# A load and two groups of squares moved in the first block of an eight-core trunk kernel

## The diff under test

The rotary rows of block 0 are issued ahead of the last two loads of shift weights. The squares of block 1's tokens (norm1(1)) stand ahead of the pooling-input products in the plan and not behind them. The squares of block 2's tokens (norm2(2)), with GpSimd's send, wait and read-back and the load of block 3's tokens, stand behind block 0's query products and not ahead of its last two gate products.

```diff
@@ make_plan
                 stage("foldu", slot=True, p=p)
+            norm1(1)
         for p in range(2):
             stage("u", {"u": 1}, slot=True, p=p, fold_sl=spots("foldu", 4), **B)
         u_sl = spots("u", 2 * N_BLOCKS)
         if b == 0:
-            norm1(1)
             stage("loadT", **block(2))
...
-        if b + 2 < N_BLOCKS:
+        if 0 < b and b + 2 < N_BLOCKS:
             norm2(b + 2)
...
             stage("q", {"q": 1}, slot=True, p=p, qt_sl=spots("qt", 1), fold_sl=spots("foldq", 1), **B)
+        if b == 0:
+            norm2(2)
         stage("store1", {"st": 1}, sa_sl=spots("gate", 4)[:2], q_sl=spots("q", 3), p_sl=p_sl, sq_end=sq_end[N_BLOCKS - 1] if b == N_BLOCKS - 2 else 0, **B)
@@ sync_program
                         e.dma_start(out=ada_d[m - 1], in_=w_ada0b[m - 1]).then_inc(adad_in[m - 1], 16)
+                    e.dma_start(out=ropeK[:], in_=rope_k[0:512].rearrange("(t p) c -> p t c", p=128)).then_inc(ropeK_in, 16)
                     for u in range(2):
                         e.dma_start(out=ada_d[3][:, u], in_=w_ada0b[3, :, u]).then_inc(adad_in[3 + u], 16)
...
                     e.dma_start(out=W_pef[:], in_=w_qpe[:]).then_inc(pef_in, 16)
-                    e.dma_start(out=ropeK[:], in_=rope_k[0:512].rearrange("(t p) c -> p t c", p=128)).then_inc(ropeK_in, 16)
                     e.dma_start(out=ropeT[:], in_=rope_t[:, :, 0:512]).then_inc(ropeT_in, 16)
```

## The computation

```python
shift, scale, gate = jnp.split(jax.nn.silu(cond) @ w_ada[l] + b_ada[l], 3, axis=-1)
h = rmsnorm(x, norm_pre[l]) * (1 + scale) + shift
q_lat, kv_lat, k_pe, gate_a, pool_in, gate_b = jnp.split(h @ w_in, SPLITS_AB, axis=-1)
q = (rmsnorm(q_lat, q_norm) @ w_uq).reshape(B, T, MLA_HEADS, QK_NOPE + QK_ROPE)
ckv = rmsnorm(kv_lat, kv_norm)
keys_pe = jnp.concatenate([axial_rope(k_pe, rows), ctx_kpe], axis=1)
o_a = mla_attend(q_nope, axial_rope(q_pe, rows), k_nope, keys_pe, v)
o_b = multiscale_pool(pool_in, w_pool, pool_scale)
x = x + gate * rmsnorm(mixed @ w_out, norm_post[l])
...
h = rmsnorm(x, norm_pre[1]) * (1 + scale) + shift      # odd layer: chunked gMLP
```

## Baseline

| | value |
|---|---|
| median of 3 runs | 1842.31 us (1839.97 to 1842.69) |
| the profiled execution's own time, its span | 1841.74 us, 1840.7 us |
| spans of the 8 cores | 1833.1 to 1840.7 us, granted clock 0.993 to 0.996 |
| PE busy | 1780.1 us, 97% of the span |
| ACT, DVE, POOL busy | 1005.9, 925.9, 261.9 us |
| chain that ended last | PE 80%, DVE 6%, DMA 5%, POOL 3%, issue 3%, ACT 2% |

### Its profile

The page is one execution under the profiler, slowest core; times in us unless marked ns, Lnnn a source line. Parts: engine busy times, 40 slices in busy tenths (PEclk is TensorE's granted clock), DMA queues, the critical chain, the costliest instruction groups (busy, mean ns, idle before and its releaser), DMA issues.

```text
span 1840.7 us, 34752 instructions; the slowest of 8 cores (1833.1 to 1840.7 us)
## 1 busy us (share of the span) xinstructions
PE 1780.1 (97%) x12659; PEld 924.5 (50%) x12659; DVE 925.9 (50%) x1494; ACT 1005.9 (55%) x1411; POOL 261.9 (14%) x439
## 2 busy tenths in 40 slices
PE   5899999999999999999999998999999999999997
PEld 1444545445555555555555554444444444444443
DVE  2455656523333333311111125777867777777776
ACT  1255554457777777777777765434424434344342
POOL 1111111100000200000000001313314213133140
PEclk9899999999999999999999999999999999999999
DMA  9959898332313982121010002113123031130211
GB/s 245 222 165 251 247 248 255 118 110 89 110 47 104 182 203 88 58 77 53 2 53 1 13 12 104 58 58 115 35 81 115 1 115 69 47 126 22 82 47 46
DMA packets 58811, 187.43 MB, mean 102 GB/s; under 512 B 8979, under 2 KB 17299, under 8 KB 53013
## 3 DMA queue, kind: packets, MB, share of 16 engines
q1 hardware_dynamic: 50454, 167.04, 28.1%
q0 software_dynamic: 6752, 18.04, 5.9%
q10 hardware_dynamic: 1440, 0.12, 0.1%
HBM read 153.62 MB, written 47.49 MB: 109 GB/s over the span
## 4 chain that ended last, share of the span: by engine, by line
PE 80%; DVE 6%; DMA 5%; issue 3%; POOL 3%; ACT 2%; SPq 0%; another core or an unknown queue 0%; DVEq 0%; POOLq 0%; ACTq 0%
PE ps L806 37%; PE ps L991 14%; PE ps L1005 14%; PE ps L988 8%; PE ps L894 2%; DMA rs_d<-sb_rstd 2%; DMA sb_ada_f<-w_ada0b 2%; POOL sb_rstd L1565 2%; ACT sb_junk L1105 2%; PE ps L967 1%; PE ps L1054 1%; PE ps L1075 1%; POOL sb_epsd L1563 1%; DVE sb_z L1551 1%; DVE sb_z L1479 1%
## 5 line engine op out<-in xcount | busy, mean ns | idle before, releaser
L1182 ACT ACTIVATE sb_PT<-ps 128x1024 bf16<-128x1024 f32 x552 | 536.2, 1021 | 155.9 <-PE ps L988 155.9
L991 PE MATMUL ps<-sb_q,sb_ckvT 128*128 128x512 bf16 x1088 | 326.5, 382 | 0.0
L1005 PEld LDWEIGHTS ps<-sb_ckv_aug,sb_PT 128*128 128x128 bf16 x4416 | 275.4, 98 | 73.7 <-issue 11.1
L1005 PE MATMUL ps<-sb_ckv_aug,sb_PT 128*128 128x129 bf16 x4416 | 304.0, 220 | 2.6 <-DVE sb_Oc L1406 0.9
L806 PE MATMUL ps<-sb_h1T,sb_W_inc 128*128 128x512 bf16 x1280 | 282.8, 379 | 0.0
L1563 POOL TENSOR_SCALAR sb_epsd<-sb_ms 128x1 f32<-128x1 f32 (+1 forms) x150 | 67.1, 447 | 1089.4 <-ACT sb_junk L1105 1086.6
L1406 DVE COPY sb_Oc<-ps 128x387 f32<-128x387 f32 (+1 forms) x60 | 27.2, 510 | 369.3 <-PE ps L1005 368.7
L806 PEld LDWEIGHTS ps<-sb_h1T,sb_W_inc 128*128 128x128 bf16 x1280 | 124.0, 98 | 143.9
L1105 ACT ACTIVATE sb_junk<-ps 128x1024 bf16<-128x1024 f32 (+2 forms) x160 | 106.9, 675 | 138.4 <-PE ps L806 98.2
L988 PE MATMUL ps<-sb_q,sb_kpeT 64*128 64x512 bf16 x1088 | 165.1, 381 | 0.0
L1214 ACT ACTIVATE sb_uu<-ps 128x512 f32<-128x512 f32 x80 | 47.8, 597 | 193.6 <-PE ps L806 191.3
(11 more groups left out here) (177 smaller groups left out, 1971.2 us busy)
## 6 DMA issues: line engine op xcount, KB each, us to landing
sb_ada_s<-w_ada SPq DMA_DIRECT2D x32, 512.0 KB, 5.5
sb_x<-xs SPq DMA_DIRECT2D x6, 2048.0 KB, 22.7
sb_xT<-xsT SPq DMA_DIRECT2D x6, 2048.0 KB, 15.0
sa_d<-sb_sa SPq DMA_DIRECT2D x8, 1024.0 KB, 23.1
sb_sa<-sa_d SPq DMA_DIRECT2D x8, 1024.0 KB, 8.7
sb_x3a<-xs SPq DMA_DIRECT2D x16, 512.0 KB, 6.5
sb_x3b<-xs SPq DMA_DIRECT2D x16, 512.0 KB, 6.0
ys<-sb_x3a SPq DMA_DIRECT2D x16, 512.0 KB, 2.8
```

Source lines behind the costliest of these rows:

```text
L991: ins = e.matmul(out, ckvT[:, j * 128:(j + 1) * 128], q_[:, h0 + h, p0:p0 + w], start=not rope_first, stop=rope_first)
L1005: ins = e.matmul(O_acc(n0 + n_), P_[:, c:c + 128], ckv_aug[:, j, 0:129], start=new and (n0 + n_) % 3 == 0, stop=(a["end"] or not a["sample ...
L1182: e.activation(out=PT[:, a["f"] % 4], in_=SL[a["sl"]][:], func=AF.Exp, scale=SM_SCALE).then_inc(free[a["sl"]])
```

## Timing with the edit

About level: a run takes 0.36% more time than it did.

The changed kernel took 1850.88 us against 1842.61 us for the kernel before (six runs of each). The ratio is 1.0036 with a 95% interval of 1.0021 to 1.0051: slower by 0.36%, 6.6 us.

The account below looks back on a forecast made before the run. TensorE, busy for 97% of the span, was taken as the bound. About 5.4 us gained against a new wait of about 8 gave net 2.7 us lost, taken as 2: 1844.3 us, between 1838.5 and 1848.5.

Parts of the forecast that it names:

- Three waits of block 0 close, for 5.4 us: Block 0's fold products (2.1, 1.3 us) and block 1's transposes (2.0) stop waiting; TensorE reaches block 1 5.4 us earlier.
- GpSimd waits 9.5 us, or a little less, for its send: Behind block 2's squares, GpSimd's wait runs from 108.0 to 117.5 at the old 9.50 us; taken a little shorter.
- The gate product waits about 8 us: Block 1's first gate product could begin at 113.4, but k's slot is free at 121.5: about 8 us.
- The net loss is the wait less the gain: At block 1's start the new wait eats the gain: net 2.7 us lost at the old transfer time, taken as 2.
- The time of core 5 is the kernel's time: Times read on core 5, such as block 1's gate product at 118.80, were carried to the kernel's end without slack.
- The send comes back in 3 us, for 1838.5: Small send to DRAM returns in 3 us, not 9.5; slot free at 115.0, about 1838.5 us; faster by over 0.2%: 0.18.

## Looking back

### Why the prediction was right in its mechanism and too low in its time

The prediction was 1844.3 us, between 1838.5 and 1848.5, most likely within 0.2%. Measured were 1850.88 us, above that range, and 0.36% slower than before. The main cause is the one it named: GpSimd's wait for the send of block 2's factors now stands, behind block 0's queries, just ahead of the powers of block 1's k, so k's PSUM slot comes free late and the first gate product of block 1 waits, 5.0 to 10.1 us on the eight cores. With block 2's squares and send put back and the rest of the change kept, the wait was gone and the kernel took 1841.13 us against 1841.06 before; with them moved alone, the wait was there (5.0 to 9.8 us).

- *Three waits of block 0 close, for 5.4 us.* They closed. The 5.4 us were read on core 5, which alone waited over 3 us for the rotary rows; on the mean of the eight cores these waits were 2.8 us. Yet the way from block 0's first gate product to block 1's became 4.9 us shorter on the mean (50.4 to 45.5 us), so the size nearly held, partly by luck: products of block 0 also ran faster, the pooling-input products in 7.7 us against 8.5. Only 3.1 us of it arrived, because block 0's first gate product itself started 1.8 us later in that execution (66.8 against 65.0 us). In the three other kernels with the rotary rows early it started at 65.0 to 65.4, so the cause of this shift is open.
- *GpSimd waits 9.5 us, or a little less, for its send.* It waited 6.5 to 11.4 us, 10.23 on core 4; "a little less", because block 2's transposed tokens no longer load beside it, held on four of the eight cores; the other four waited over 10.
- *The gate product waits about 8 us.* 8.9 on core 4 and 7.5 on the mean: this held.
- *The net loss is the wait less the gain.* This is the step that failed: it took TensorE to be as fast behind the idle stretch as ahead of it. TensorE came back at a granted clock of 0.50, and the 32 matmuls of the first two gate products took 8.96 to 9.77 us where they had taken 7.07: 2.15 us on the mean, 2.7 on core 4. The kernel before could have told: there block 0's pooling-input products, as many matmuls of the same size behind waits of 1.5 to 2.4 us, took 8.5 to 8.8 us on seven of eight cores. With this term core 4 loses 8.9 + 2.7 - 1.1 = 10.5 us (1.1 is the 4.0 that its way became shorter, less a start 2.9 later), and block 0's pooling products, which follow, did start 10.5 us later (133.97 against 123.46). On the mean 7.5 + 2.15 - 3.1 = 6.6 us are lost and 2 were forecast; of the 4.6 between them the clock is 2.15, the later start 1.8, the gain 0.5 and the wait 0.1. That 6.6 us is also what the ratio gives (0.36% of 1842.61) is partly luck: its interval is 3.9 to 9.4 us, and in the two executions the mean span grew by 5.6 and the longest by 8.7.
- *The time of core 5 is the kernel's time.* Core 5 was the slowest of one execution. In the profiled execution of the changed kernel it lost nothing (its span fell from 1840.7 to 1838.2 us), in three others it spanned 1836.7 to 1847.6. Cores 0, 3, 4 and 7 had the four longest waits (8.9 to 10.1 us), their spans grew by 8.2 to 14.3 us, and core 4 sets the end: the kernel pays for the cores on which the send takes longest.
- *The send comes back in 3 us, for 1838.5.* No core came near it; the shortest wait was 6.5 us.

Two rivals were left by the traces. With GpSimd's wait and read-back alone put behind block 1's k powers, the gate product ran without a wait and in 7.07 us, so block 2's squares in ScalarE's order didn't hold the slot. That kernel's ratio was 1.0031 (0.9995 to 1.0068), and 2.4 us of the loss stayed when one run with a lower clock on two cores is left aside (1843.3 us against 1840.9): VectorE then waited 4.3 to 6.6 us for the factors, and block 1's queries 4.0 to 6.3 us behind it. And the early rotary rows, behind which the last shift weights now queue, cost nothing that can be measured: with them alone the kernel took 1839.49 us against 1841.06, ratio 0.9993 (0.9982 to 1.0003).

The Trainium skill's page "TensorE: Matmul & The Clock Gate" (Part 1) gives TensorE an idle level of 1.2 GHz and a busy one of 2.4 GHz; the 0.50 granted behind the 8.9 us stop agrees. What stays open: why the send takes 6.5 us on some cores and 11.4 on others, why block 0 began later in that execution, and the 2.8 us by which core 4's span grew beyond the 10.5 lost in block 1.

### What to carry to other kernels

GpSimd's wait of 10.2 us for its own send held all that stood behind it in its program. So when such a send and wait are moved later, look at what the same engine has to do next and who waits for that. Price an idle stretch of TensorE with the slower matmuls behind it, not with its length alone. And read gains and prices on every core and from a common point, since the slowest core of one execution need not be the slowest of the next: here the three waits were 5.4 us on it and 2.8 on the mean, and the start of block 0 moved by up to 6 us between cores and executions.

### What the runs showed that was not expected

- Behind stops of 5.0 to 10.1 us the next 32 matmuls took 8.96 to 9.77 us and not 7.07, on all eight cores; block 1's last two gate products, 32 matmuls behind a wait of at most 0.2 us, took 7.07.
- A send of 2 KB to DRAM held GpSimd for 6.5 to 11.4 us while block 3's tokens and the gate and query stores were under way. The Trainium skill's page "DMA: Bandwidth & Descriptors" (Latency and other measured facts) gives some 800 ns as the floor of a tiny transfer; here this send came nowhere near it.
- With block 2's squares and send moved alone, cores 2 and 3 were granted 0.81 from about 129 to 289 us, behind block 1's stop, while cores 0 and 1 of their die ran at 1.00 (160 to 240 us). They ended 23 us behind the slowest of the other six cores (1871.4 against 1848.4); no run here shows what sets it off.
